# First mixer's input projection as split tiles, and the first two split tiles behind each norm side by side

**Profiler page.** How to read it: one execution, slowest core, us unless ns; L and a number is a source line. 1 busy time by engine, 2 the same in 40 slices (tenths; PEclk the granted TensorE clock), 3 DMA queues, 4 the chain that set the end, 5 groups by cost and what they waited for, 6 DMA issues and landing times.

```text
span 3063.6 us, 58305 instructions
## 1 busy us (share of the span) xinstructions
PE 2980.6 (97%) x19920; PEld 2720.8 (89%) x19920; DVE 2234.2 (73%) x4764; ACT 1633.2 (53%) x3372; POOL 62.1 (2%) x112
## 2 busy tenths in 40 slices
PE   7998999999999999999999999999999999999998
PEld 6888899999987778889999988888898999888996
DVE  5336499888779985649898877777486678765786
ACT  1112557778644443655777854444555258463674
POOL 3000000000001100000000000000000000000000
PEclk8999999999999999999999999999999999999999
DMA  9521455444468863445444445555442145432453
GB/s 389 193 89 40 140 186 166 152 162 142 157 241 308 309 212 112 156 145 186 163 155 159 145 162 188 188 189 187 140 138 83 38 165 177 160 119 89 148 175 117
DMA packets 137692, 503.14 MB, mean 164 GB/s; under 512 B 15312, under 2 KB 15440, under 8 KB 137264
## 3 DMA queue, kind: packets, MB, share of 16 engines
q1 hardware_dynamic: 122544, 445.63, 43.2%
q0 software_dynamic: 14976, 55.19, 5.0%
HBM read 498.65 MB, written 2.10 MB: 163 GB/s over the span
## 4 chain that ended last, share of the span: by engine, by line
PE 81%; DVE 5%; ACT 4%; issue 1%; DVEq 0%; ACTq 0%
PE PB L535 14%; PE PB L536 14%; PE PB L537 13%; PE PA L581 9%; PE PA L582 9%; PE PA L580 8%; PE PA L777 4%; PE PB L525 2%; DVE w_low L2229 2%; PE PA L992 1%; PE PA L1165 1%; PE PA L631 1%; PE PB L601 1%; DVE BIG L2255 1%; ACT h_high L1308 1%
## 5 line engine op out<-in xcount | busy, mean ns | idle before, releaser
L1205 ACT ACTIVATE w_high<-ring 128x512 fp32r<-128x512 f32 x1548 | 962.2, 630 | 847.6 <-PE PA L582 466.4
L2229 DVE TENSOR_TENSOR w_low<-ring,w_high 128x512 fp32r<-128x512 f32 x1548 | 1051.0, 691 | 429.7 <-ACT w_high L1205 414.1
L535 PE MATMUL PB<-h_high,w_low 128*128 128x256 f32 x3792 | 1083.8, 286 | 15.2 <-DVE h_low L1895 6.2
L536 PE MATMUL PB<-h_low,w_high 128*128 128x256 f32 x3792 | 1067.9, 282 | 0.0
L537 PE MATMUL PB<-h_high,w_high 128*128 128x256 f32 x3792 | 1066.1, 281 | 0.0
L535 PEld LDWEIGHTS PB<-h_high,w_low 128*128 128x128 f32 x3792 | 721.4, 190 | 32.4 <-DVE h_low L1895 14.7
L536 PEld LDWEIGHTS PB<-h_low,w_high 128*128 128x128 f32 x3792 | 715.6, 189 | 0.2
L537 PEld LDWEIGHTS PB<-h_high,w_high 128*128 128x128 f32 x3792 | 714.5, 188 | 0.0
L581 PE MATMUL PA<-w_high,a_low 128*128 128x512 f32 x1200 | 476.3, 397 | 0.0
L580 PE MATMUL PA<-w_low,a_high 128*128 128x512 f32 x1200 | 470.4, 392 | 4.3 <-DVE a_low L2238 3.6
L582 PE MATMUL PA<-w_high,a_high 128*128 128x512 f32 x1200 | 474.0, 395 | 0.0
(11 more groups left out here) (334 smaller groups left out, 2704.1 us busy)
## 6 DMA issues: line engine op xcount, KB each, us to landing
ring<-tiles SPq DMA_DIRECT2D x842, 512.0 KB, 3.3
BIG<-ada POOLq DMA_DIRECT2D x96, 512.0 KB, 6.6
BIG<-skew POOLq DMA_DIRECT2D x4, 512.0 KB, 5.0
X<-x SPq DMA_DIRECT2D x1, 1024.0 KB, 5.8
skew<-BIG POOLq DMA_DIRECT2D x1, 1024.0 KB, 6.3
out<-X SPq DMA_DIRECT2D x4, 256.0 KB, 2.1
con<-consts SPq DMA_DIRECT2D x1, 911.0 KB, 8.8
BIG<-masks POOLq DMA_DIRECT2D x1, 768.0 KB, 6.7
```

Of the source, the lines that this page charges most:

```text
L535: mm(dst, lhs_l, high, start=start, stop=False, skip_group_check=True)
L536: mm(dst, lhs_h, low, start=False, stop=False, skip_group_check=True)
L1205: fn(tile_half(w_high, s, b), ring[:, at:at + HALF], ACT.Identity).then_inc(sem("high_ready"), 1)
L2229: tt(tile_half(w_low, s, b), ring[:, at:at + HALF], tile_half(w_high, s, b).bitcast(F32), ALU.subtract).then_inc(sem("low_ready"), 1)
```

**Starting point.**

| what | value |
|---|---|
| time, median of 3 runs (lowest to highest) | 3068.2 us (3067.02 to 3068.53) |
| the profiled execution: its time, its span | 3065.36 us, 3063.6 us |
| mean granted TensorE clock, share of full speed | 0.991 |
| PE (TensorE matmul) busy | 2980.6 us (97%) |
| PEld (weight load, overlaps PE) busy | 2720.8 us (89%) |
| DVE (VectorE) busy | 2234.2 us (73%) |
| ACT (ScalarE) busy | 1633.2 us (53%) |
| read from HBM | 498.65 MB, 163 GB/s over the span |

**Computes.**

```python
def hgrn2_mixer(h, w_in, lb, norm_g, w_out):
    proj = h @ w_in                     # [256, 1024] @ [1024, 5120]
    q, f_fw, f_bw, i_in, g = jnp.split(proj, 5, axis=-1)
    f = lb + (1.0 - lb) * jax.nn.sigmoid(f_logit)   # for each direction
    ...                                 # k = 1 - f, decayed attention both ways
    o = rms_norm(o_fw + o_bw, norm_g) * jax.nn.silu(g)
    return o.reshape(B, S, D_MODEL) @ w_out

# each sublayer of the first block: h = rms_norm(x) * (1 + scale) + shift
# shift, scale and gate are six slices per layer of silu(c) @ w_ada + b_ada
# x = x + gate * sublayer(h)
```

**Modification.** The 40 tiles of the first mixer's input become split tiles: ScalarE rounds them, VectorE makes the differences, and the norm's output is written split. One group of conditioning tiles (the gate of the first expert layer) is moved from the beginning to the end of the order, and VectorE's accumulation, which was a loop by itself, is dealt out one tile for each weight tile; the gate arithmetic of the mixer is dealt out in the same way. The masks that share space with w_low are loaded after the projection and not before it. Behind each norm that is followed by split tiles (seven places, the first mixer among them), the first two tiles take each pair as it comes, both of them, in a given sequence, without filler products between the pairs. In the even mixer (gated delta) and the odd mixer some steps are done at other tiles, and the fillers there are fewer (5 and 6 become none and 4). The differences of the second tile behind some norms are made earlier. The core of the diff:

```diff
@@ -98,11 +98,14 @@
 ]
 STREAM_AT, STREAM_USED = columns(STREAM)
 
-RUNS = [("hg_out", DC), ("wq0", 2 * PEER_HEADS), ("experts0", 2 * NKEYS), ("lru_out", DC), ("wq1", 2 * PEER_HEADS), ("experts1", 2 * NKEYS),
+RUNS = [("hg_in", 5 * DC), ("hg_out", DC), ("wq0", 2 * PEER_HEADS), ("experts0", 2 * NKEYS), ("lru_out", DC), ("wq1", 2 * PEER_HEADS), ("experts1", 2 * NKEYS),
         ("even_in", 42), ("even_out", DC), ("up0", 3 * FC), ("odd_in", 24), ("odd_out", DC), ("up1", 3 * FC)]
 SPLIT_AT, _ = columns(RUNS)
 SPLIT_TILES = [STREAM_AT[run][0] + k for run, n in RUNS for k in range(n)]
 
+
+ADA_ORDER = [0, 1, 2, 3, 4, 6, 7, 8, 9, 10, 11, 5]
+LATER, LAST = 5, 11
 
 GROUPS = T // 4
 SPLIT_US, TILE_US, GROUP_US = 1.28, 2.86, 0.87
...
@@ -448,9 +452,6 @@
             sp.wait_ge(sem("ada_used"), DC)
             for s in range(1, RING):
                 load(s, s)
-            sp.dma_start(LOW_MASKS, masks_in[:, MASK_LOW:MASK_LOW + PAIR_LEVELS * P])\
-                .then_inc(sem("way_masks_loaded"), 16)
-
             def reload(n, it, run):
 
                 if run is None:
...
                     for n in range(n0 + RING * full, n1):
                         reload(n, 0, run)
+                if run == "hg_in":
+                    sp.wait_ge(tile_done, 5 * DC - 1)
+                    sp.dma_start(LOW_MASKS, masks_in[:, MASK_LOW:MASK_LOW + PAIR_LEVELS * P])\
+                        .then_inc(sem("way_masks_loaded"), 16)
             for i in range(DC // 2):
                 sp.wait_ge(sem("x_out"), 4 * DC // 2 + i + 1)
...
@@ -536,37 +541,60 @@
                 mm(dst, lhs_h, low, start=False, stop=False, skip_group_check=True)
                 return mm(dst, lhs_h, high, start=False, stop=stop, skip_group_check=True)
 
-            def split_product(dst, k, it, step, fresh=None, busy=(0, 0, 0, 0)):
+            def split_product(dst, k, it, step, fresh=None):
 
                 for b in range(2):
                     pe.wait_ge(sem("low_ready"), it * (2 * step) + (2 * k + b + 1))
                     for q in range(4):
                         m = 4 * b + q
                         if fresh is not None and m % 2 == 0:
-                            stay_busy(busy[m // 2])
                             pe.wait_ge(sem("h_split"), fresh[m // 2])
                         ins = passes(dst, k, b, q, h_high[:, m * T:(m + 1) * T],
                                      h_low[:, m * T:(m + 1) * T], m == 0, m == DC - 1)
                     ins.then_inc((sem("mid_tile"), tile_done)[b], 1)
 
+            SIDE_BY_SIDE = [(i, part) for part in range(DC // 2) for i in range(2)]
+            ONE_LATER = [(0, 0), (0, 1), (1, 0), (1, 1), (0, 2), (1, 2), (0, 3), (1, 3)]
+
+            def fresh_two(q, k, fresh, busy, sequence):
+
+                for i in range(2):
+                    if q + i >= 4:
+                        pe.wait_ge(taken, q + i - 3)
+                stay_busy(busy)
+                for i, part in sequence:
+                    b = part // 2
+                    if part % 2 == 0:
+                        pe.wait_ge(sem("low_ready"), 2 * (k + i) + b + 1)
+                    pe.wait_ge(sem("h_split"), fresh[part])
+                    for m in (2 * part, 2 * part + 1):
+                        ins = passes(product_slot(q + i), k + i, b, m % 4, h_high[:, m * T:(m + 1) * T],
+                                     h_low[:, m * T:(m + 1) * T], m == 0, m == DC - 1)
+                    if part % 2:
+                        ins.then_inc((sem("mid_tile"), tile_done)[b], 1)
+
             def fresh_pairs(order=(0, 1, 2, 3)):
 
                 h0 = w.value(sem("h_split"))
                 w.up(sem("h_split"), DC // 2)
                 return [h0 + order.index(i) + 1 for i in range(DC // 2)]
 
-            NORMED, MIXED = (12, 2, 2, 2), (0, 0, 0, 0)
-
-            def split_linear(name, order=(0, 1, 2, 3), busy=MIXED):
+            NORMED = 12
+
+            def split_linear(name, order=(0, 1, 2, 3), sequence=None, edges=None):
 
                 s0, (q0, n) = SPLIT_AT[name][0], product_at[name]
-                h0 = fresh_pairs(order)
+                if edges is None or edges[0] <= 2:
+                    h0 = fresh_pairs(order)
 
                 def body(k, it):
-                    pe.wait_ge(taken, it * 4 + (q0 + k - 3))
-                    split_product(product_slot(q0 + k), s0 + k, it, 4, h0 if k == 0 else None, busy)
-
-                spans(pe, body, (0, 1, n) if any(busy) else (0, n))
+                    if q0 + k >= 4:
+                        pe.wait_ge(taken, it * 4 + (q0 + k - 3))
+                    split_product(product_slot(q0 + k), s0 + k, it, 4, h0 if k == 0 else None)
+
+                if sequence:
+                    fresh_two(q0, s0, h0, NORMED if q0 else 0, sequence)
+                spans(pe, body, edges or ((2, n) if sequence else (0, n)))
 
             def split_sums(j, k, it, step, first=False, last=False):
 
...
@@ -743,7 +771,7 @@
                     sums(before + h, 2)
 
             def peer(layer):
-                split_linear(f"wq{layer}", busy=NORMED)
+                split_linear(f"wq{layer}", sequence=ONE_LATER)
                 all_taken(f"wq{layer}")
...
@@ -800,13 +828,14 @@
                 if layer == 0:
                     pe.wait_ge(sem("up_taken"), c0 + NKEYS)
                     ada(LATER, LATER + 2, PB)
+                    ada(LAST, LAST + 1, PB)
                 for j in range(4 * steps + 1, NKEYS):
                     down(j)
                 turn_sums()
 
             def conv_ffn(i):
                 s0, c0 = SPLIT_AT[f"up{i}"][0], 2 * NKEYS + i * FC
-                split_linear(f"up{i}", busy=NORMED)
+                split_linear(f"up{i}", sequence=SIDE_BY_SIDE)
 
                 def down(j, it=0):
                     split_sums(c0 + j, s0 + 2 * FC + j, it, 4, j == 0, j == FC - 1)
...
@@ -936,14 +965,16 @@
                     ins.then_inc(sem("gdn_psum"), 1)
 
                 for j in range(n):
-                    pe.wait_ge(taken, q0 + j - 3)
-                    split_product(product_slot(q0 + j), s0 + j, 0, 4, h0 if j == 0 else None, NORMED)
+                    if j == 0:
+                        fresh_two(q0, s0, h0, NORMED, SIDE_BY_SIDE)
+                    if j >= 2:
+                        pe.wait_ge(taken, q0 + j - 3)
+                        split_product(product_slot(q0 + j), s0 + j, 0, 4)
                     if j == 0:
                         mixing()
                     if j == 3:
                         beta_rows()
-                    if j == 4:
-                        stay_busy(5, IDLE_EVEN)
+                    if j == 5:
                         gam_columns()
                     if 5 <= j < 8:
                         gam_row(2 * (j - 5))
@@ -952,10 +983,10 @@
                         values(j // 19)
                     if j == n - 4:
                         pe.wait_ge(sem("attention_out_taken"), 4 * TT)
-                        stay_busy(6, IDLE_EVEN)
+                        stay_busy(4, IDLE_EVEN)
+                        gdn_values()
+                    if j == n - 3:
                         gdn_squares(0)
-                    if j == n - 3:
-                        gdn_values()
                     if j == n - 2:
                         gdn_squares(1)
                     if swa_step(j, 0) is not None:
...
@@ -1134,9 +1168,9 @@
             ada(0, 1, PB)
             ada(1, 2, PB[:, 512:], False)
             pe.wait_ge(sem("mod_ready"), w.up(sem("mod_ready"), 2))
-            linear("hg_in", H, sem("h_ready"), 0, 3 * DC)
+            split_linear("hg_in", sequence=SIDE_BY_SIDE, edges=(2, 4, HG_ADA))
             ada(2, LATER)
-            linear("hg_in", H, None, 3 * DC)
+            split_linear("hg_in", edges=(HG_ADA, 5 * DC))
             all_taken("hg_in")
             pe.wait_ge(sem("mod_ready"), w.up(sem("mod_ready")))
             decay_attention(HG, TMP)
...
@@ -1240,24 +1274,25 @@
                 for k in range(first, DC):
                     split_high(name, k)
 
-            def split_evacuate(run, first):
+            def split_evacuate(run, first, funcs=((0, ACT.Identity),)):
 
                 q0, n = product_at[run]
                 r0 = STREAM_AT[run][0]
 
                 def copied(j, it=0):
-                    if j == first:
+                    if j == first and q0 + first > 0:
                         act.wait_ge(taken, q0 + first)
+                    func = [f for at, f in funcs if at <= j][-1]
                     act.wait_ge(tile_done, it * 4 + (r0 + j + 1))
                     fn(BIG[:, bass.ds(it * (4 * T) + j * T, T)], product_slot(q0 + j),
-                       ACT.Identity).then_inc(taken, 1)
+                       func).then_inc(taken, 1)
 
                 def tile(k, it):
                     split_high(run, k, it, 4)
                     if k - 2 >= first:
                         copied(k - 2, it)
 
-                spans(act, tile, (2, first + 2, first + 3, n) if first else (2, 3, n))
```

(126 more changed lines are left out.)

**After the run.** Run time went down by 1.3%.

The changed kernel takes 3027.45 us in the median of 4 runs (3025.56 to 3029.0), against 3067.61 us for the kernel before in the same rounds. The ratio is 0.987, with a 95% interval of 0.9853 to 0.9887: faster by 40.2 us, about 1.3%. The forecast of 3035 us, with 3020 to 3050 around it, held it.

The account below looks back on a forecast made before the run. TensorE was taken to bound the kernel where the change acts. Terms: -22 + 2 - 11 - 3 + 1.5 + 0.6 + 1 = -31 us, perhaps 2 us more, so -33: 3035 us, range 3020 to 3050.

Parts of the forecast that it names:

- main step: First mixer's input: split tiles take TensorE 2.84 us each, not 3.43; 38 of 40 tiles save 22 us.
- first mixer's start and density: First mixer: first two tiles wait for pairs, some 2 us lost; nearly full VectorE costs 1.5 us, dense DMA 1 us.
- even mixer's steps: Even mixer: seven filler products of 0.43 us leave its path, saving 3 us.
- moved group: Eight column sums, 2 us, given back where the last group is summed; eight accumulations moved to the expert stage cost 0.6 us.
- side-by-side step: Six later norms: first two tiles end at last pair + 1.42 us; 2.1 us each, 12.7 together, say 11.
- hand-over losses: Six later norms: allowance that lowers the side-by-side gain from 12.7 us to 11 us.
- way to slower: Seven norms: without fillers TensorE's clock stays lower some 12 us, 6 us lost each; about 3085 us; chance of slower 0.04.

**Why the prediction was right.**

The kernel became 40.2 us faster, where 33 us were forecast, and the time lies in the range. Its main step holds; the prices of the first mixer's start and density, of the even mixer's steps and of the moved group were mis-sized, and the side-by-side step had its reason wrong in one place of six.

The main cause is that a tile of the first mixer's input takes TensorE 2.80 us as three passes per block, and took 3.43 us at full precision. The forecast had 38 tiles by 0.59 us, 22 us. With the full-precision products put back alone, the stage took 294.8 us, against 272.1 us in the mean of five kernels that have the split tiles (270.3 to 273.9 us): 22.6 us. Another 2.4 us were gone in that variant already, as eight column sums had left the stage; the sums took 9.1 us before and 5.5 us in it. A full-precision product takes 0.43 us. The Trainium skill, "FP8 and Floating Point Precision", section "TensorE Precision Notes", says that true FP32 is four passes, high and low part of one operand by those of the other, of which a split tile leaves out low by low. By that a pass of it would be 0.107 us, an estimate; the trace shows two records for such a product and not its passes. A split pass stands 117 to 119 ns behind the one ahead, so three of them save 18% of a tile and not 25%. The formula of the Trainium skill for an isolated matmul, "TensorE: Matmul & The Clock Gate", section "Back-to-back issue gap", gives 109 ns for 256 columns at the higher clock, as an estimate; the rows have 117 to 119 ns, and the measurement decides.

The forecast took off 2 us for the first mixer's start (the two first tiles must wait for activations that write the input twice) and 2.5 us for VectorE and DMA being almost full. At most 1.3 of these 4.5 us came, and this is the largest miss. TensorE did wait longer for its first input, 3.5 us and not 1.7, but the two first tiles have fewer passes as well, which the sum had left out, and they were done 11.1 us after the conditioning was ready, 11.0 before. From 45.7 to 170 us TensorE was idle for 0.2 us, though VectorE was busy for 27 of 30 us and DMA moved 388 GB/s at 60 to 90 us. Taking 38 tiles by the measured 0.63 us, 23.9 us, against the 22.6 us measured leaves 1.3 us for both losses, less than the scatter of the stage.

Behind six later norms the first two tiles now share each normalised pair as it comes, without filler products between the pairs. This was forecast at 2.1 us for each, 11 us after hand-over losses. Going back to one tile after the other, with the old fillers, makes the six stretches longer by 2.1, 1.0, 2.6, 2.1, 2.1 and 2.1 us, 12.1 us. The 1.0 us is the order's 2.1 us less a fall of the clock that the changed kernel has in that stage and the variant has not: 54.6 us with it, 53.5 us in a variant without it. In five places the reason is the one given: three quarters of the second tile's work, 18 passes of 0.119 us, are done while the pairs still come in. In the sixth, the even mixer, it is not: there twelve fillers end only when the pairs are there, the order makes no difference (292.7 us either way), and the gain is the six fillers that were on the path. The forecast had not seen that these fillers were path there.

The even mixer's other fillers and steps were forecast at 3 us and were 4.3 us.

The conditioning group that was moved to the first expert layer was forecast to cost 2.6 us there and cost 5.5 us: 2.4 us for 16 more records of column sums, 0.6 us in the first 125 down tiles (352.82 us, and 352.26 before), with eight more accumulations beside them, and 2.5 us because TensorE's clock fell to 1.2 GHz behind 6 us of sums, so that twelve passes took 0.43 us and not 0.23. Summing the last group one tile later, with nothing else changed, gave 1.6 us of it back.

The forecast's way to slower was a clock that stays low without fillers. It did not come, and the runs show why. With the two tiles one after the other and no fillers, the granted clock was 0.72 in the mean over the 8 us behind the first feed-forward's norm in which the pairs come, and the stage took 140.3 us; with fillers it took 138.2 us, and side by side, without fillers, 136.1 us. Without fillers the clock fell in four of the five places where the pairs come late, and in the second query stage it did not. The second tile's passes do what the fillers did. The 3085 us named for this case do not follow from its terms: seven norms by 6 us and the first mixer's lost 22 us, on top of 3035 us, are 3099 us.

Some 3 us of the gain come from stretches whose products the edits left alone, and the forecast had no term for them. The up part of the first expert layer is 1.6 us shorter: the kernel before has 3.4 us at the lower clock in it, the changed kernel none. In all seven kernels run, those with such a fall there took 437.9 us and those without 436.4 us. The RG-LRU stretch is 1.7 us shorter: behind its norm the clock was low for 6.8 us before and is low for 3.4 us now, while the same column sums and filler products run. With the fall that the changed kernel has in the second query stage (1.1 us) the net is some 2 us. Why the clock falls at one place and not at another was not shown, so this part of the gain is not to be counted on.

The sum came close partly by luck. In the profiled executions the first mixer with the stretch ahead of it gave 24.3 us (forecast 19.5), the six norms 12.1 (11), the even mixer's steps 4.3 (3), the stretches without edits 3.2 (none), small gains at the odd mixer and the second feed-forward 1.3 (2), and the moved group took 5.5 (2.6). The extra cost of the moved group hid a part of what the first mixer gave beyond the forecast.

**What to carry to other kernels.**

Where TensorE is the bound and the products are full precision, count the passes: three short passes for four, at the price of one activation and one subtraction per half tile on engines that have room. Where the input of a projection arrives piece by piece, give each piece to two output tiles: the gaps get real work, the clock stayed up here as it did with filler products, and three quarters of the second tile are done when the last piece comes. Filler products are worth their place only in a gap; behind another wait they are path, so look at each place where a helper puts them.

**What the runs showed of the hardware.**

- TensorE's clock fell in runs of one-column matmuls although the engine counts as busy: 6.0 us of them ended at a granted clock of 0.50, and the next 512-column passes stood 0.43 us apart, not 0.23. After 3.6 us of them the clock stayed at 1.00 in one kernel and fell in another.
- The same instructions had a fall of the clock in some kernels and none in others. One of 3.4 us cost 1.6 us where TensorE was the bound: the up part of the first expert layer took 436.4 us in four kernels and 437.9 us in three.
- The same code took 270.3 to 273.9 us for the first mixer in the five kernels that have it, and 136.1 to 137.0 us from the first feed-forward's norm to its first down product in four kernels, without a fall of the clock there. Differences of a microsecond between single stretches can be this scatter. The even mixer, the up part and the query stages repeat within 0.05 us where the code and the falls of the clock are the same.
